# Half-slot tracking of the output weight, and new places for norm sums, pool mixing, first loads and the last norm, in an eight-core decoder step

## The chip, the cores and the metric

One Trainium2 chip, eight cores, one program on all of them. Each core holds one of eight prompts (2048 tokens) and 64 of the 512 sample tokens (16 sequences of 4), and runs the whole four-layer trunk on them; the weights are the same for all, and nothing passes between cores. The metric is the device time of the slowest core in microseconds (us), lower being better. PE is the matmul engine (TensorE), DVE is VectorE, ACT is ScalarE, POOL is GpSimd, SP is the engine that only issues transfers here. A transfer (DMA) is issued from SP's queue or POOL's.

## The reference

Even layers mix tokens with a causal pooling beside a chunked spatial gate, odd layers with a Conformer convolution; a squared-ReLU MLP (FFN) follows each, RMSNorm stands before each, and one more at the end.

```python
def pool_gate_layer(x, hist, p0, g_norm, w_in, pool_w, pool_scale, ln_g, ln_b, w_s, b_s, w_out):
    h = rmsnorm(x, g_norm)
    z = h @ w_in                                     # (B, L, 512 a | 512 u | 512 v)
    a = z[..., :D_POOL]
    uv = jax.nn.gelu(z[..., D_POOL:], approximate=False)
    u, v = uv[..., :D_GMLP], uv[..., D_GMLP:]
    v = layernorm(v, ln_g, ln_b)
    pool_out, new_hist = multiscale_pool(a, hist, p0, pool_w, pool_scale)  # windows 2,4,8,16, minus the token
    gate_out = u * chunk_spatial_gate(v, w_s, b_s)   # causal mixing inside 128-token chunks
    out = jnp.concatenate([pool_out, gate_out], axis=-1) @ w_out
    return x + out, new_hist, v

def sqrelu_ffn(x, g_norm, w1, w2):                   # w1 (1024, 4096), w2 (4096, 1024)
    h = rmsnorm(x, g_norm)
    return x + jnp.square(jax.nn.relu(h @ w1)) @ w2
# per layer: mixer, then sqrelu_ffn; after four layers rmsnorm(x, norm_final)
```

## The kernel before

**Layout.** X holds the activations in f32, channels on partitions, all tokens resident. Tiles are T0 to T3 (512 prompt tokens each, `XT512`) and a sample tile SMP (64 tokens); `XT256` are halves of 256. A holds the normalised activations in bf16. Matmul results go to eight PSUM banks handed out in turn by `bank()`; a bank is free again when its reader on ACT or DVE is done.

**Weights.** `ring` has two slots of 32 KB per partition, and loads go to them in turn. `load_unit` loads a mixer's weight, in parts that matmuls can wait for one at a time (`slot_keys(s, j)`, `NPART`). The claim of every part covers the whole slot. `load_ffn` loads a quarter of the FFN's w1 into a slot's first half (key `("rf", s, 0)`) and of w2 into the second. All these are issued by POOL and change f32 to bf16 on the way.

**Order.** `Sched` records for each key its last writer and its readers; keys whose byte ranges overlap (`place`) count as one another's. From that it writes a semaphore wait ahead of an instruction. Each engine runs its instructions in the order in which the program emits them, so an emission order is also a queue order on each engine.

**The gating mixer, `ab_layer`.** For each tile, `z` runs four v groups (`v_mm`, L639: matmuls, a GELU on ACT at L644 into `vf`, statistics on DVE), `v_root` and `v_norm`, then four a groups (`a_mm`, L681; ACT copies them into `a_ext`), `windows` (POOL sums, which end with a copy of the halo that the next tile needs), and four u groups (`u_mm`, L701; GELU into `u`). The norm of a coming tile is spread through `z` in seven pieces by `ab_norm`: p[0] squares of half the channels (L546), p[1] sums of these on PE (L555) and squares of the rest, p[2] the remaining sums, p[3] root (L563), p[4] reciprocal on DVE (L567), p[5] and p[6] four multiplies each (L331). `pm` (L760) mixes the pooled channels, `gate` (L775, then L792 and L795 on DVE) does the spatial gate, `proj_out` (L343) multiplies by the output weight and adds into X. `u` and `vf` lie in the second half of the slot whose first half holds the output weight. `ab_derive` makes the masked gate weights and biases on DVE (L517 to L534) and PE (L529), and for layer 0 runs before the first tile; for layer 2 in the FFN before.

**The FFN, `ffn_layer`.** Four quarters q; in each, every tile runs H (L392: w1, squared ReLU by ACT L398 and DVE L400) and, one tile later, O (L412: w2; DVE adds into X at L417). The next layer's input weight is loaded in quarter 3, its output weight at the head of the next layer. In the last layer, `final_norm_tile` follows the O of the tile before (L315 squares, L320 sums, L324 root, L325 reciprocal, L1339 multiplies, then a transfer to yT).

**The start.** SP issues the first 256 tokens and the constants; the second 256 wait for the v part of the input weight, T1 for the part with a and u; T2, T3 and SMP follow T1 on the queue.

Of the kernel before, what the change touches and what calls it, by code (L numbers as in the profile page):

```python
# [145 lines left out]
def build_program(depth_run=DEPTH):  # L146
# [120 lines left out]
    NPART = 3  # L267
# [44 lines left out]
    def norm_stats(tl, sq, rt, rstd, pre):  # L312
        n = tl.n
        S.op("act", tl.xk(), [(pre + "sq",)],
             lambda e: e.activation(out=sq[:, :, :n], in_=X[:, :, tl.x0:tl.x0 + n], func=AF.Square))  # L315
        b = bank()

        def mm(e):
            for c in range(8):
                ins = e.matmul(psum[:, b, :n], lhsT=ones_b[:], rhs=sq[:, c, :n], start=(c == 0), stop=(c == 7))  # L320
            return ins
        S.op("pe", [(pre + "sq",), ("ones",)], [("ps", b)], mm)
        S.op("act", [("ps", b), ("eps",)], [(pre + "rt",)],
             lambda e: e.activation(out=rt[:, :n], in_=psum[:, b, :n], func=AF.Sqrt, scale=1.0 / D, bias=eps_t[:, 0:1]))  # L324
        S.op("dve", [(pre + "rt",)], [(pre + "rstd",)], lambda e: e.reciprocal(out=rstd[:, :n], in_=rt[:, :n]))  # L325

# [8 lines left out]
    def proj_out(tl, slot, woff):  # L335
        n = tl.n
        w = rview(slot, woff, 8, D)
        for o in range(8):
# [7 lines left out]
            S.op("pe", tl.ak() + slot_keys(slot), [("ps", b)], mm)  # L346
# [19 lines left out]
    def ffn_layer(layer, next_unit_loader, after_last_O=None, pre_slots=None, tail=None, late=None):  # L366
# [37 lines left out]
        def O(tl, slot, hb):  # L404
            n = tl.n
            w2 = rview(slot, 8192, 8, 1024)
            for o in range(8):
                b = bank()

                def mm(e, o=o, b=b):  # L410
                    for j in range(8):
                        ins = e.matmul(psum[:, b, :n], lhsT=w2[:, j, o * 128:(o + 1) * 128], rhs=hids[hb][:, j, :n],  # L412
                                       start=(j == 0), stop=(j == 7))
                    return ins
                S.op("pe", [("hid", hb, j) for j in range(8)] + [("rf", slot, 1)], [("ps", b)], mm)
                S.op("dve", [("ps", b)] + tl.xk(o), tl.xk(o),
                     lambda e, o=o, b=b: e.tensor_tensor(out=X[:, o, tl.x0:tl.x0 + n], in0=psum[:, b, :n],  # L417
                                                         in1=X[:, o, tl.x0:tl.x0 + n], op=ALU.add))

        tiles = XT512  # L420
# [157 lines left out]
    def ab_layer(i, layer, s_in, s_out):  # L578
# [116 lines left out]
        def u_mm(tl, c):  # L695
# [8 lines left out]
            S.op("pe", tl.ak() + slot_keys(s_in, 1), [("ps", b)], mm)  # L704
# [769 lines left out]
```

How the kernel before makes its waits and increments, by code:

```python
    def _wait(self, e, need):  # L84
        for s, c in need.items():
            if e == "pe" and s == "pe":
                continue
            if self.seen[e].get(s, 0) >= c:
                continue
            self.eng[e].wait_ge(self.sems[s], c)
            self.seen[e][s] = c
# [10 lines left out]
    def op(self, e, reads, writes, fn, after=()):  # L102
        self._wait(e, self._deps(reads, list(writes) + list(after)))
        ins = fn(self.eng[e])
        self.cnt[e] += 1
        ins.then_inc(self.sems[e], 1)
        self._commit([(e, self.cnt[e])], reads, writes)
# [1 line left out]
    def dma(self, q, stream, reads, writes, fn, after=()):  # L109
        qs = (q,) if isinstance(q, str) else q
        names = [stream] if len(qs) == 1 else [stream + e for e in qs]
        need = self._deps(reads, list(writes) + list(after))
        for e, st in zip(qs, names):
            self._sem(st)
            self._wait(e, need)
        turns = Turns([self.eng[e] for e in qs])
        for st, ins in zip(itertools.cycle(names), fn(turns)):
            self.cnt[st] += 16
            ins.then_inc(self.sems[st], 16)
        self._commit([(st, self.cnt[st]) for st in names], reads, writes)
# [166 lines left out]
    def load_unit(parts):  # L288
# [11 lines left out]
                    dst = dst[:, :, lo:hi]  # L300
                S.cnt[st] += 16
                nc.gpsimd.dma_start(out=dst, in_=src).then_inc(S.sems[st], 16)
                S._commit([(st, S.cnt[st])], [], [("ring", s, j)])
```

## Time and profile before

| | us |
|---|---|
| median of three timed runs | 3332.25 |
| fastest and slowest of the three | 3038.87, 3425.47 |
| the profiled execution, its own time | 3043.35 |
| its span, on the slowest core (core 2) | 3042.3 |
| spans of the eight cores | 3000.6 to 3042.3 |
| PE busy | 2814.9 (93%) |
| DVE, ACT, POOL busy | 1604.0, 905.8, 327.0 |

The span runs from the first to the last instruction. Busy PE is not PE at its peak: matmuls are pipelined, and with the granted clock low the same matmul is longer. In the timeline a row gives the start, the length, the engine and line, what is written and read, and in brackets how long the engine had been idle and what released it. The order of stages on core 2: mixer 0 to about 285 us, FFN 0 to 780, convolution 1 to 1040, FFN 1 to 1538, mixer 2 to 1747, FFN 2 to 2240, convolution 3 to 2480, FFN 3 and the last norm to the end.

### The profile page before, as it was taken

Reading aid. Unit: us, or ns where it says so; the run is one execution under the profiler, and the core shown is the slowest. Engines: PE = TensorE matmul, PEld = TensorE weight load, DVE = VectorE, ACT = ScalarE, POOL = GpSimd, SP = SyncE. Lnnn points to the kernel's source line nnn. Section 1 sums busy time; section 2 is a strip of 40 time slices with the busy share of each in tenths; the row PEclk is TensorE's granted clock in tenths of the full one; section 3 lists DMA queues with packets and bytes.
Section 4 is the critical chain, followed back from the end, with each engine's and each line's share of the span. In section 5 each row is a group of like instructions: output and inputs, shape, how many; then the busy total and the mean of one; then the engine's idle time right before and its main releaser. Section 6 shows DMA issues by size and latency. Waiting matters only on the chain.

```text
span 3042.3 us, 47808 instructions; the slowest of 8 cores (3000.6 to 3042.3 us)
## 1 busy us (share of the span) xinstructions
PE 2814.9 (93%) x16592; PEld 1401.1 (46%) x16592; DVE 1604.0 (53%) x2638; ACT 905.8 (30%) x1520; POOL 327.0 (11%) x330
## 2 busy tenths in 40 slices
PE   2888999999997999999978899999999799999995
PEld 1334444444565444444434344444447454444443
DVE  2655644445665774444456574444556577444446
ACT  1432311212456432111233331111235553111122
POOL 0643000000121000000035400000003100000000
PEclk9878999999998999999989999999999899999997
DMA  9005231130204363030210342031221265113002
GB/s 201 10 4 93 42 56 29 28 56 5 47 2 94 50 96 56 1 56 12 45 29 1 58 80 52 6 55 17 40 29 25 43 101 84 28 29 56 1 29 87
DMA packets 138185, 139.37 MB, mean 46 GB/s; under 512 B 54016, under 2 KB 91520, under 8 KB 137856
## 3 DMA queue, kind: packets, MB, share of 16 engines
q0 software_dynamic: 57184, 97.72, 19.4%
q1 hardware_dynamic: 80768, 38.59, 5.8%
q8 instruction: 140, 2.29, 0.3%
q14 instruction: 93, 0.76, 0.1%
HBM read 202.49 MB, written 14.15 MB: 71 GB/s over the span
## 4 chain that ended last, share of the span: by engine, by line
PE 83%; DVE 5%; DMA 4%; ACT 4%; issue 3%; POOL 1%; SPq 0%; DVEq 0%; ACTq 0%; POOLq 0%
PE psum L392 30%; PE psum L412 30%; PE psum L1029 5%; PE psum L1087 4%; PE psum L343 3%; PE psum L681 2%; PE psum L1244 2%; PE psum L701 2%; DMA ring<-ffn_w 1%; ACT ring L1148 1%; DMA ring<-ab_w_in 1%; PE psum L639 1%; DVE ring L1143 1%; DMA X<-xT 1%; PE psum L439 1%
## 5 line engine op out<-in xcount | busy, mean ns | idle before, releaser
L392 PE MATMUL psum<-A,ring 128*128 128x512 bf16 (+1 forms) x5120 | 943.9, 344 | 13.8 <-DVE A L331 9.2
L412 PE MATMUL psum<-work,ring 128*128 128x512 bf16 (+1 forms) x5120 | 931.2, 343 | 9.5 <-DVE work L400 5.9
L398 ACT ACTIVATE work<-psum 128x512 f32<-128x512 f32 (+1 forms) x640 | 334.0, 522 | 1434.6 <-PE psum L392 1376.5
L392 PEld LDWEIGHTS psum<-A,ring 128*128 128x128 bf16 x5120 | 433.8, 98 | 499.1 <-issue 29.4
L412 PEld LDWEIGHTS psum<-work,ring 128*128 128x128 bf16 x5120 | 434.1, 98 | 495.0 <-issue 12.6
L400 DVE TENSOR_TENSOR work<-psum,work 128x512 bf16<-128x512 f32 (+1 forms) x640 | 381.3, 597 | 517.2 <-ACT work L398 469.7
L417 DVE TENSOR_TENSOR X<-psum,X 128x512 f32<-128x512 f32 (+1 forms) x640 | 371.6, 596 | 456.0 <-PE psum L412 455.9
L1029 PE MATMUL psum<-work,ring 128*128 128x512 bf16 x1024 | 241.1, 398 | 28.8 <-DVE work L1043 19.4
L331 DVE SCALAR_TENSOR_TENSOR A<-X,pcols_sb,work 128x256 bf16<-128x256 f32 (+2 forms) x360 | 189.4, 590 | 1.3 <-DVE work L567 0.2
L1029 PEld LDWEIGHTS psum<-work,ring 128*128 128x128 bf16 x1024 | 103.2, 102 | 159.2 <-issue 53.2
L131 POOL DMA_DIRECT2D ring<-ffn_w x32 | 28.2, 885 | 1260.7 <-PE psum L392 769.8
L1087 PE MATMUL psum<-A,work 128*128 128x256 bf16 x1152 | 150.6, 278 | 9.9 <-DVE work L1043 9.5
L343 PE MATMUL psum<-A,ring 128*128 128x512 bf16 (+1 forms) x640 | 127.1, 367 | 0.0
L1087 PEld LDWEIGHTS psum<-A,work 128*128 128x128 bf16 x1152 | 114.2, 100 | 26.8 <-issue 10.9
L727 POOL TENSOR_TENSOR work<-work 128x526 f32<-128x526 f32 (+4 forms) x92 | 101.1, 1099 | 180.6 <-ACT work L693 168.6
L1037 DVE TENSOR_TENSOR A<-psum,work 128x512 bf16<-128x512 f32 x64 | 44.2, 691 | 113.3 <-ACT work L1035 106.2
L348 DVE TENSOR_TENSOR X<-psum,X 128x512 f32<-128x512 f32 (+1 forms) x80 | 47.9, 599 | 98.2 <-PE psum L343 98.1
L989 DVE TENSOR_TENSOR work<-mask_sb,work 128x1152 bf16<-128x1152 bf16 x128 | 96.2, 752 | 0.5
L555 PE MATMUL psum<-work,ones_b 128*128 128x512 bf16 (+2 forms) x104 | 27.1, 393 | 70.6 <-ACT work L546 70.6
L343 PEld LDWEIGHTS psum<-A,ring 128*128 128x128 bf16 x640 | 58.4, 106 | 67.4 <-issue 30.2
L639 PE MATMUL psum<-ring,A 128*128 128x512 bf16 (+1 forms) x272 | 76.1, 443 | 8.5 <-DVE A L331 8.4
L1101 ACT ACTIVATE ring<-psum,pcols_sb 128x256 f32<-128x256 f32 x128 | 60.7, 475 | 65.4 <-PE psum L1091 37.4
(142 smaller groups left out, 1964.0 us busy)
## 6 DMA issues: line engine op xcount, KB each, us to landing
ring<-ffn_w POOLq DMA_DIRECT2D x32, 2048.0 KB, 15.7
ring<-c_w_pw POOLq DMA_DIRECT2D x2, 4096.0 KB, 27.7
yT<-X SPq DMA_DIRECT2D x8, 1024.0 KB, 4.4
X<-xT SPq DMA_DIRECT2D x3, 2048.0 KB, 29.8
ring<-ab_w_in POOLq DMA_DIRECT2D x2, 2048.0 KB, 28.3
ring<-ab_w_out POOLq DMA_DIRECT2D x2, 2048.0 KB, 35.1
A<-A SPq DMA_DIRECT2D x64, 64.0 KB, 3.0
A<-A POOLq DMA_DIRECT2D x64, 64.0 KB, 2.7
```

The costliest lines, as they stand in the source:

```text
L331: lambda e, c=c: e.scalar_tensor_tensor(out=dst_fn(c), in0=X[:, c, tl.x0:tl.x0 + n], scalar=pcols[:, gidx + c:gidx + c + 1], in1=rstd[:, : ...
L343: ins = e.matmul(psum[:, b, :n], lhsT=w[:, k, o * 128:(o + 1) * 128], rhs=At(tl, k), start=(k == 0), stop=(k == 7))
L392: ins = e.matmul(psum[:, b, :n], lhsT=w1[:, k, j * 128:(j + 1) * 128], rhs=At(tl, k), start=(k == 0), stop=(k == 7))
L398: lambda e, b=b, rb=rb: e.activation(out=rb[:, :n], in_=psum[:, b, :n], func=AF.Relu))
L400: lambda e, b=b, rb=rb, j=j: e.tensor_tensor(out=hids[hb][:, j, :n], in0=psum[:, b, :n], in1=rb[:, :n], op=ALU.mult))
L412: ins = e.matmul(psum[:, b, :n], lhsT=w2[:, j, o * 128:(o + 1) * 128], rhs=hids[hb][:, j, :n], start=(j == 0), stop=(j == 7))
L417: lambda e, o=o, b=b: e.tensor_tensor(out=X[:, o, tl.x0:tl.x0 + n], in0=psum[:, b, :n], in1=X[:, o, tl.x0:tl.x0 + n], op=ALU.add))
L639: ins = e.matmul(psum[:m, b, :], lhsT=At(tl, k)[:, sbk * 128:sbk * 128 + m], rhs=w_in[:, k, 1024:1536], start=(k == 0), stop=(k == 7))
L727: lambda e, cur=cur, to=to, sh=sh, lo=lo: e.tensor_tensor(out=sl(to, lo, L), in0=sl(cur, lo, L), in1=sl(cur, lo - sh, L - sh), op=ALU.add))
L989: lambda e: e.tensor_tensor(out=dgs[j], in0=mask4[:].unsqueeze(1).to_broadcast([128, ND, 32, 4]), in1=wP[:, blk].unsqueeze(2).to_broadcast ...
L1029: ins = e.matmul(psum[:, b, :], lhsT=w1[:, k, o + c * 128:o + (c + 1) * 128], rhs=h[:, k, :], start=(k == 0), stop=(k == 7))
L1087: ins = e.matmul(psum[:, b, 0:256], lhsT=dgs[j][:, d], rhs=gluP[:, blk, 8 - d:8 - d + 256], start=(d == 0), stop=(d == ND - 1))
```

## The change

Six edits go together.

1. The output weight is loaded by `load_half`, whose key covers the first half of a slot only. `proj_out` waits for that key; the input weight has four parts (`NPART` = 4) instead of three, as a and u are loaded separately.
2. In the mixer, `pm` of the tile before moves from in front of the a groups to behind them. p[0] of the norm of the coming tile is emitted ahead of the projection that precedes `z`; p[1] comes after the second v group instead of the first, p[2], p[3] and p[4] after the first a group.
3. The sample tile's norm moves from the head of `z(T2)` to before `proj_out(T0)`.
4. In layer 0, only the first 256 tokens are normalised ahead of `z(T0)`; the second 256, and p[0] of T1, come between its second and third v group, p[1] after the fourth. `ab_derive` moves behind `z(T0)`.
5. The second 256 tokens are loaded without a wait; T1 waits for the u part.
6. In the last FFN's quarter 3 the sample tile comes first. The final norm is cut into pieces (`final_pieces`) that are called from inside H of the tile two later; the last O is done in two halves of 256 tokens, with pieces inside. The result goes out in half the channels at a time.

```diff
-    NPART = 3
+    NPART = 4
+    def load_half(src):
+        s = slot_ctr[0] % 2
+        slot_ctr[0] += 1
+        S.place(("half", s), "ring", 2 * s * SLOT, SLOT)
+        S.dma("pool", "d_h%d" % s, [], [("half", s)], lambda e: [e.dma_start(out=rview(s, 0, 8, D), in_=src)])
+        return s
...
-            S.op("pe", tl.ak() + slot_keys(slot), [("ps", b)], mm)
+            S.op("pe", tl.ak() + [("half", slot)], [("ps", b)], mm)
...
+            if q == 3 and last:
+                tiles = [XT512[4]] + XT512[:4]
...
+                if q == 3 and last and ti >= 2:
+                    hooks = final_pieces(tiles[ti - 2], sq, rt, rstd)
                 hb = H(q, tl, slots[q], hooks)
                 if pend is not None:
-                    O(*pend[:3])
-                    if pend[3] == 3 and after_last_O is not None:
-                        if fin_pend:
-                            after_last_O(fin_pend.pop(0), sq, rt, rstd)
-                        fin_pend.append(pend[0])
-                pend = (tl, slots[q], hb, q)
+                    O(*pend)
+                pend = (tl, slots[q], hb)
...
+        if not last:
+            O(*pend)
+            return
+        O(*pend, hooks=final_pieces(XT512[2], sq, rt, rstd), n=256)
+        O(*pend, hooks={2 * j: fn_ for j, fn_ in final_pieces(XT256[6], sq, rt, rstd).items()}, lo=256, n=256)
+        for fn_ in final_pieces(XT256[7], sq, rt, rstd).values():
+            fn_()
...
+        def z(tl, p, pooled_of=None, before=()):
+            for sbk in range(4):
+                for fn_ in before[sbk:sbk + 1]:
+                    fn_()
                 v_mm(tl, sbk, 128)
-                if sbk == 0 and p:
+                if sbk == (3 if before else 1):
                     p[1]()
             v_root(tl)
             v_norm(tl)
-            if mid:
-                mid()
             for c in range(4):
                 a_mm(tl, c)
-                if c == 0 and p:
+                if c == 0:
+                    p[2]()
+                    p[3]()
                     p[4]()
+            if pooled_of:
+                pm(pooled_of)
+            p[5]()
             windows(tl)
             for c in range(4):
                 u_mm(tl, c)
+            p[6]()
...
+        p = ab_norm(T[1], gm)
         if layer == 0:
+            run(ab_norm(XT256[0], gm))
+            q = ab_norm(XT256[1], gm)
+            z(T[0], p, None, [lambda: None, lambda: None, lambda: (run(q), p[0]())])
             ab_derive()
+        else:
+            p[0]()
+            z(T[0], p)
         gate(T[0])
-        z(T[1], [ab_norm(T[2], gm)], lambda: pm(T[0]))
+        p = ab_norm(T[2], gm)
+        p[0]()
+        z(T[1], p, T[0])
+        run(ab_norm(SMP, gm))
+        p = ab_norm(T[3], gm)
+        p[0]()
         proj_out(T[0], s_out, 0)
         gate(T[1])
-        z(T[2], [ab_norm(SMP, gm), ab_norm(T[3], gm)], lambda: pm(T[1]))
+        z(T[2], p, T[1])
+        p = ab_norm(T[0], PC_NFFN + layer * 8)
+        p[0]()
         proj_out(T[1], s_out, 0)
         gate(T[2])
         z_sample()
-        z(T[3], [ab_norm(T[0], PC_NFFN + layer * 8)], lambda: pm(T[2]))
+        z(T[3], p, T[2])
...
-                (0, (8, 1536), wv[:, :, 0:1024], (0, 1024)),
+                (0, (8, 1536), wv[:, :, 0:512], (0, 512)),
+                (0, (8, 1536), wv[:, :, 512:1024], (512, 1024)),
...
+    def final_pieces(tl, sq, rt, rstd):
+        subs = [tl] if tl.n <= 256 else [XT256[tl.x0 // 256], XT256[tl.x0 // 256 + 1]]
...
+        a = subs[0]
+        if len(subs) == 1:
+            return {0: lambda: sqr(a), 1: lambda: root(a), 2: lambda: app(a, 0), 3: lambda: app(a, 4)}
+        b_ = subs[1]
+        return {0: lambda: sqr(a), 2: lambda: root(a), 3: lambda: (app(a, 0), sqr(b_)), 4: lambda: app(a, 4),
+                5: lambda: root(b_), 6: lambda: app(b_, 0), 7: lambda: app(b_, 4)}
...
-    load_x(1, XT256[1], slot_keys(0, 0))
-    load_x(2, XT512[1], slot_keys(0, 1))
+    load_x(1, XT256[1], [])
+    load_x(2, XT512[1], slot_keys(0, 2))
...
-            s_out = load_unit(unit_w(w_out_d[i]))
+            s_out = load_half(w_out_d[i].rearrange("(kc p) n -> p kc n", p=128))
```

`final_pieces` makes squares (`sqr`, ACT), sums, root and reciprocal (`root`) and four multiplies with their transfer (`app`) callable one by one; the number before each is the group of H or O ahead of which it is emitted.

## Rows read from the trace of the kernel before

**Rows 1.** Page, first part: PE's busy time, share, instructions.

```profile
PE 2814.9 (93%) x16592; PEld 1401.1 (46%) x16592; DVE 1604.0 (53%) x2638; ACT 905.8 (30%) x1520; POOL 327.0 (11%) x330
```

**Rows 2.** Chain of work at the start: start us, length us, what.

```profile
3.96 35.61 DMA ring<-ab_w_in
...
39.63 23.02 DMA X<-xT
```

**Rows 3.** Timeline of the start: start, length, instruction, [idle before, releaser].

```profile
53.16 0.68 DVE L517 TENSOR_TENSOR work<-work 128x512 bf16<-128x512 bf16 x1
...
54.62 0.69 DVE L523 TENSOR_TENSOR work<-work 128x512 bf16<-128x512 f32 x1
...
80.55 3.34 DVE L567 RECIPROCAL work<-work 128x512 f32<-128x512 f32 x1
...
83.99 9.27 DVE L331 SCALAR_TENSOR_TENSOR A<-X,pcols_sb,work 128x512 bf16<-128x512 f32 x8
...
93.51 3.51 PE L639 MATMUL psum<-ring,A 128*128 128x512 bf16 x8 [4.55 <-DVE A L331]
```

**Rows 4.** Timeline of PE in mixer 0: first and last of five waits.

```profile
107.01 0.57 PE L760 MATMUL psum<-work,ring 128*128 128x512 bf16 x1 [1.83 <-POOL work L738]
...
222.42 9.87 PE L681 MATMUL psum<-A,ring 128*128 128x512 bf16 x32 [2.18 <-ACT work L563]
```

**Rows 5.** Timeline of all engines, FFN 1 to mixer 2.

```profile
1520.63 2.03 PE L392 MATMUL psum<-A,ring 128*128 128x64 bf16 x64
...
1538.18 1.89 PE L639 MATMUL psum<-ring,A 128*128 128x512 bf16 x8
...
1539.01 0.88 POOL L302 DMA_DIRECT2D ring<-ab_w_out  x1 [99.42 <-DVE X L417]
...
1553.92 1.28 ACT L644 ACT_TABLE_LOAD   x1 [28.50 <-DMA ring<-ab_w_out]
...
1557.76 1.86 PE L555 MATMUL psum<-work,ones_b 128*128 128x512 bf16 x4 [11.65 <-ACT work L546]
...
1578.97 3.18 PE L639 MATMUL psum<-ring,A 128*128 128x512 bf16 x8 [3.82 <-DVE A L331]
```

**Rows 6.** The same timeline: first and last POOL step of T0's windows.

```profile
1563.92 1.06 POOL L727 TENSOR_TENSOR work<-work 128x526 f32<-128x526 f32 x1 [23.86 <-ACT work L693]
...
1592.21 0.51 POOL L752 COPY work<-work 128x60 f32<-128x60 f32 x1
```

**Rows 7.** Timeline of PE in mixer 2: first and last of five waits.

```profile
1592.23 0.59 PE L760 MATMUL psum<-work,ring 128*128 128x512 bf16 x1 [2.52 <-POOL work L738]
1592.61 8.39 PE L681 MATMUL psum<-A,ring 128*128 128x512 bf16 x32
...
1692.10 7.07 PE L681 MATMUL psum<-A,ring 128*128 128x512 bf16 x32 [2.54 <-ACT work L563]
```

**Rows 8.** Timeline of all engines in FFN 3's last quarter.

```profile
2877.37 13.98 PE L392 MATMUL psum<-A,ring 128*128 128x512 bf16 x64
...
2995.18 15.43 PE L412 MATMUL psum<-work,ring 128*128 128x512 bf16 x64 [5.95 <-DVE work L400]
...
3011.95 1.90 ACT L315 ACTIVATE work<-X 128x2048 bf16<-128x2048 f32 x1
...
3014.08 3.26 DVE L1339 SCALAR_TENSOR_TENSOR X<-X,pcols_sb,work 128x256 f32<-128x256 f32 x8
```

**Rows 9.** Page, DMA issues: count, KB, median us to landing.

```profile
yT<-X SPq DMA_DIRECT2D x1, 256.0 KB, 3.8
```

**Rows 10.** Busy time by stretch, core 2: PE, PEld, DVE, ACT, POOL, clock, DMA.

```profile
100.00:190.00 90.00, 83.70 (x328) 34.47 (x326) 52.28 (x74) 32.23 (x46) 51.46 (x45) 0.79 0.00 1
335.00:700.00 365.00, 364.14 (x2034) 172.04 (x2033) 160.26 (x279) 72.62 (x134) 4.37 (x5) 1.00 0.21 36
```

**Rows 11.** The same view, core 1.

```profile
100.00:190.00 90.00, 80.44 (x440) 37.61 (x437) 61.94 (x88) 34.39 (x48) 54.76 (x47) 0.98 0.00 1
```

**Rows 12.** Cores: span and mean granted clock.

```profile
core 1: 3020.0 us, clock 0.971
core 2: 3042.3 us, clock 0.962
```

More of the change, by code:

```diff
@@ L310, in rview @@
         return ring[:, s, off:off + k * n].rearrange("p (k n) -> p k n", n=n)
[L312 to L325, printed above, removed]
     def norm_apply(tl, rstd, gidx, dst_fn, dst_keys_fn, rkey, chunks=range(8)):
@@ L364, in ffn_preload, with ffn_layer @@
         return [load_ffn_unit(unit(0)), load_ffn_unit(unit(1))]
[L366 removed]
+    def ffn_layer(layer, next_unit_loader, last, pre_slots, tail=None, late=None):
         hid0 = wbuf(("hid", 0), 16384, [8, 512], BF16, 8)
@@ L402, in H, with O @@
             return hb
-        def O(tl, slot, hb):
-            n = tl.n
+        def O(tl, slot, hb, hooks=None, lo=0, n=None):
+            n = n or tl.n
+            x0 = tl.x0 + lo
+            xk = tl.xk if n == tl.n else XT256[x0 // 256].xk
             w2 = rview(slot, 8192, 8, 1024)
             for o in range(8):
+                if hooks and o in hooks:
+                    hooks[o]()
                 b = bank()
@@ L415, in O @@
                 S.op("pe", [("hid", hb, j) for j in range(8)] + [("rf", slot, 1)], [("ps", b)], mm)
[L416 to L420, printed above, removed]
+                S.op("dve", [("ps", b)] + xk(o), xk(o),
+                     lambda e, o=o, b=b: e.tensor_tensor(out=X[:, o, x0:x0 + n], in0=psum[:, b, :n],
+                                                         in1=X[:, o, x0:x0 + n], op=ALU.add))
         slots = [None] * 4
@@ L1330, in build_program, with sqr, root, mm @@
     ydma = [0]
-    def final_norm_tile(tl, sq, rt, rstd):
-        subs = [tl] if tl.sample else [XT256[tl.x0 // 256], XT256[tl.x0 // 256 + 1]]
-        for st in subs:
-            n = st.n
-            norm_stats(st, sq, rt, rstd, "f_")
-            for c in range(8):
+    def final_pieces(tl, sq, rt, rstd):
+        subs = [tl] if tl.n <= 256 else [XT256[tl.x0 // 256], XT256[tl.x0 // 256 + 1]]
+        got = {}
+        def sqr(st):
+            S.op("act", st.xk(), [("f_sq",)],
+                 lambda e: e.activation(out=sq[:, :, :st.n], in_=X[:, :, st.x0:st.x0 + st.n], func=AF.Square))
+        def root(st):
+            n = st.n
+            b = bank()
+            def mm(e):
+                for c in range(8):
+                    ins = e.matmul(psum[:, b, :n], lhsT=ones_b[:], rhs=sq[:, c, :n], start=(c == 0), stop=(c == 7))
+                return ins
+            S.op("pe", [("f_sq",), ("ones",)], [("ps", b)], mm)
+            S.op("act", [("ps", b), ("eps",)], [("f_rt",)],
+                 lambda e: e.activation(out=rt[:, :n], in_=psum[:, b, :n], func=AF.Sqrt, scale=1.0 / D, bias=eps_t[:, 0:1]))
+            S.op("dve", [("f_rt",)], [("f_rstd",)], lambda e: e.reciprocal(out=rstd[:, :n], in_=rt[:, :n]))
+        def app(st, c0):
+            for c in range(c0, c0 + 4):
@@ L1342, in final_norm_tile @@
             ydma[0] += 1
-            S.dma("sp", "d_y%d" % (ydma[0] % 4), st.xk(), [],
-                  lambda e, st=st, n=n: [e.dma_start(out=yv[:, :, st.x0:st.x0 + n], in_=X[:, :, st.x0:st.x0 + n])])
+            S.dma("sp", "d_y%d" % (ydma[0] % 4), [k_ for c in range(c0, c0 + 4) for k_ in st.xk(c)], [],
+                  lambda e: [e.dma_start(out=yv[:, c0:c0 + 4, st.x0:st.x0 + st.n],
+                                         in_=X[:, c0:c0 + 4, st.x0:st.x0 + st.n])])
+        a = subs[0]
@@ L1380, in build_program @@
                 tail = {0: p[0], 2: p[1], 4: p[2], 5: p[3], 6: p[4], 7: p[5]}
-        ffn_layer(layer, next_loader, final_norm_tile if last else None, pre_slots=pre, tail=tail, late=late)
+        ffn_layer(layer, next_loader, last, pre, tail, late)
     S.final_wait("sp")
```

42 lines of the change are left out of this document (9 added, 33 removed).

## The prediction

> **What bounds the kernel now.** I read the page first, then the cores, the chain, and the timelines of four stretches. The page shows the matmul engine (PE) busy for 93% of the span [rows 1]: at most 7% can come from closing its gaps, and the change takes no matmul away. So the question is which gaps lie where it acts: the start, the gating mixers of layers 0 and 2, and the end.
>
> The start is a chain of transfers: the token tile T1 (2 MB) is issued only behind the input weight, at 39.63 us, and lands at 62.65 [rows 2]. Then T1's norm sets the pace: a reciprocal at 80.55, eight VectorE (DVE) multiplies ending at 93.26, and T1's first matmul at 93.51 [rows 3]. Inside mixer 0, PE waits five times for pooling, squares or roots; the first and last of these are shown [rows 4]. Mixer 2 has the same five [rows 7] and a larger one ahead of them: PE idles 11.65 us because ScalarE (ACT) stands still until the output weight has landed, whose load was issued behind the FFN's last matmul [rows 5]. At the end, norm sums stand between matmuls and the norm's chain runs alone [rows 8].
>
> The profiled execution took 3043.35 us (span 3042.3). That is 0.15% above the fastest of the three timed runs and 8.7% below their median of 3332.25, so the forecast is for executions like the profiled one. A measurement of this kernel can tell about 2% from no change, here 61 us.
>
> **Part 1, the output weight as half a slot (mixer 2).** Before, its load claims the whole slot, so it waits for the FFN's last O matmul and issues at 1539.01; u and vf lie in that slot's second half and so wait for the landing, and the first GELU's table load starts at 1553.92 [rows 5]. After, the load claims the w1 half, which is free when the sample tile's last H ends at 1522.66, 16 us sooner; vf shares the w2 half and waits for the last O only. With the first v group running from 1538.18 [rows 5], the table load can start near 1540.1. Behind it lies the chain that led to T1 in 1578.97 - 1553.92 = 25.05 us: GELUs, statistics, roots, the reciprocal and the multiplies. It keeps its members (one copy of an a group comes in, waiting squares go out), so T1 starts near 1565.2, **13.8 us** sooner. PE's own work in between (four v, four a and four u groups of 6.9 each, by the 32 matmuls in 7.07 of [rows 7], sums 1.7 and the gate 0.9) ends at 1561.5, so DVE still sets T1's start, and some 3.7 us of PE idling stays. What is late next is POOL: its window sums for one tile run from 1563.92 to 1592.7 [rows 6], 28.8 us, and move with the start.
>
> **Part 2, pool mixing behind the a projection, squares one step earlier, the sample norm ahead of the projection.** The five waits are 1.83 (first) to 2.18 (last) in mixer 0, together 10.5 us [rows 4], and 2.52 to 2.54 in mixer 2, together 12.1 [rows 7]. Pool mixing now comes one set of a groups (6.9 us) later than it did, more than PE waited for POOL. The a group that waited for a root had been given the bank of the norm sums; now the root is issued behind the first a copy and that bank comes round later. The squares are issued ahead of a 13.8 us projection. Added price one: the copy of the next tile's first a group on ACT must wait for POOL's halo copy, the last step of the window sums. In mixer 2 that ends near 1579 against a copy ready near 1576: 3 us on ACT with the root and reciprocal queued behind it. PE has the a groups in other banks and a projection's 13.8 us cover the multiplies, so I take nothing, at most 3 us a mixer. Price two: the sample norm's sums now wait for the last u GELU and a square, an estimate of 1.3 us a mixer. Matmuls that ran at half speed after a wait come back: the a groups of T1 took 8.39 against 7.07 [rows 7], 1.3 us, and I allow 2.6 in mixer 2 and 0.8 in mixer 0 for all. Sum: **10.0 us in mixer 0, 13.4 in mixer 2**; bounds 7 and 13, 10 and 16.
>
> **Part 3, first tokens and weights in parts.** The second 256 tokens no longer wait for the v weights and share the engines with them; the a and u weights become two loads. The same bytes lie ahead of T1, so I leave its landing at 62.65, bounds 3 us either way. All four v groups of T0, not one, now stand before T1's sums in PE's order and run in the dead time. After the landing: first squares to 64.8, a table load and two GELUs, second squares to 69.2, roots and T0's normalisations to 74.0, reciprocal 3.34 to 77.4, eight multiplies of 9.27 in all to 86.6. The derivation of the gate weights, 2.2 us of DVE (53.16 to 55.3, four instructions [rows 3]), was hidden in the wait for T1; now it has lost that cover and stands ahead of the gate: 88.8, its matmuls and the gate's 91.0. T1 starts at 91.2 for 93.51: **2.3 us**, bounds -1 and 5.
>
> **Part 4, the last norm in pieces, sample tile first.** Before, from T0's last H at 2877.37 to the end are 164.9 us. After: H and O of the sample tile 6.3, seven H or O sets of 13.8 [rows 8], norm sums 3.7, so O of T3 begins near 2984, and the 5.95 us wait before it (2995.18 [rows 8]) is gone. There DVE takes over. In T3's first half it has eight additions and sixteen multiplies of 0.41 (3.26 for eight [rows 8]) and two reciprocals of 1.75, 13.4 us against PE's 7; with 3.4 us before the first root they end 16.8 us in. Then squares of 1.9 while PE idles 7 us and slows; the second half's last addition comes 29.2 us in. The last 256 tokens run alone: squares 2.0, sums 1.8, root 0.5, reciprocal 1.8, multiplies 3.3, transfer 4.0 (3.8 [rows 9]): 42.6 us in. End 3026.6 for 3042.3: **15.7 us**, bounds 10 (that much more idling of PE) and 18 (PE stays fast).
>
> **Sum.** 13.8 + 10.0 + 13.4 + 2.3 + 15.7 = 55.2, and 3043.35 - 55.2 = **2988 us**. With the low ends (10 + 7 + 10 - 1 + 10 = 36) 3007, with the high ends (15 + 13 + 16 + 5 + 18 = 67) 2976.
>
> **The clock.** The slowest core had a granted clock of 0.79 from 100 to 190 us and 1.00 in FFN 0 [rows 10], while its neighbour had 0.98 in the first stretch [rows 11]. 0.79 lies between the two levels of 1.2 and 2.4 GHz; before it, PE had idled for T1 and then begun dense work. Core 2's span is 22.3 us above core 1's [rows 12]. The change removes neither that idling nor the dense work, so I leave the spell in.
>
> **Rivals.**
> A, the sum holds with the clock as profiled: 2988, own range 2976 to 3007. Chance 0.45.
> B, the sum holds and no spell of low clock falls on the slowest core: 22 us less, and the waits of mixer 0, not stretched over, were longer to begin with: 2964. For it: core 1 had none. Chance 0.25.
> C, the small engines take the gain back: with POOL's 28.8 us and DVE's norm as a chain from tile to tile, the root held behind the halo copy becomes the wait that pool mixing was; only mixer 2's start and the end are gained, 13.8 + 15.7: **3014**. Against it: a projection of 13.8 us stands between tiles. Chance 0.20.
> E, part 1 does not do what it says, since some earlier user of the first half still holds the load or the GELU: 2988 + 14 = **3002**. The claims in the code speak against it. Chance 0.06.
> D, slower: the low clock outlasts mixer 0. At 0.79 each us of dense matmuls costs 1/0.79 - 1 = 0.27 us more; FFN 0 has 364 us of them in one window [rows 10]. The gain is gone after 55/0.27 = 205 us and 2% is lost after 430, about one FFN phase: **3104** or more. Against it: the FFN ran at 1.00. Chance 0.04.
>
> **How the numbers follow.** The prediction is A's 2988. About a quarter of A lies below 2982 (0.98 of 3043), which with B makes 0.36; I say faster 0.40, as A stands so near that line. Slower is D, 0.04; the rest, 0.56, is the same. The range reaches from B's lower part to C, 2955 to 3014.
>
> **What would show it.** Right: in mixer 2 the output weight issues about 16 us before the FFN's last O ends and no GELU waits for it; T1's first v group starts some 27 us after T0's (40.8 before); between T1 and T3 no wait over 1.5 us on PE for POOL or a root; O of T3 starts some 43 us before the end. Wrong: new PE waits on ACT copies that POOL released; T1 landing after 66 us; the last squares more than 32 us after O of T3 began; a granted clock near 0.8 in an FFN window.

## The result and the profile after

| | before | after |
|---|---|---|
| timed runs, us | 3038.87 to 3425.47, median 3186.43 of 4 | 2961.23 to 2963.85, median 2962.78 of 4 |
| profiled execution, us | 3043.35 | 2962.09 |
| slowest core's span, us | 3042.3 (core 2) | 2960.9 (core 4) |

The ratio of after to before is 0.9746, with a 95% interval of 0.9723 to 0.977: faster by 2.5%. (Executions that ran long, with cores at a lower mean clock than the others, as low as 0.80, are left out of this ratio and of every range below.) The ratio is not like with like, though: the executions of before in it had, by their clocks or their times, the spell of low granted clock that the prediction describes, and the four of after had not. Like with like, the gain is 1.9 to 2.0% (after_again, below).

The page, the spans and the busy time by stretch of the kernel after, for cores 2 and 4:

```profile
PE 2774.3 (94%) x16656; PEld 1398.1 (47%) x16656; DVE 1621.7 (55%) x2646; ACT 907.4 (31%) x1522; POOL 334.9 (11%) x332
...
core 2: 2950.3 us, clock 0.974
...
core 4: 2960.9 us, clock 0.974
...
100.00:190.00 90.00, 85.02 (x468) 40.06 (x466) 70.92 (x94) 42.23 (x67) 57.25 (x56) 0.98 0.02 4
```

The last row is core 2. It answers to [rows 10]: there 0.79, here 0.98. No core of this execution has the spell of low clock. So core 2 before and core 4 after are not alike, and the stages are compared on core 4, which had no spell in either:

```profile
core 4: 3016.5 us, clock 0.973
```

(the kernel before). From 3016.5 to 2960.9 are **55.6 us**, for a predicted 55.2. By stage on core 4: T1's first v group in mixer 0 moved by 0.1 us, the rest of mixer 0 by 15.8, mixer 2's start by 10.9, the rest of mixer 2 by 12.9, the last quarter by 14.8; the remaining 1 us or so lies in between.

**The start**, timeline of core 4, after:

```profile
43.95 23.83 SPq L131 DMA_DIRECT2D X<-xT  x4
...
65.97 1.91 ACT L544 ACTIVATE work<-X 128x2048 bf16<-128x2048 f32 x1 [24.28 <-DMA X<-xT]
...
77.37 3.33 DVE L565 RECIPROCAL work<-work 128x512 f32<-128x512 f32 x1
80.80 9.61 DVE L324 SCALAR_TENSOR_TENSOR A<-X,pcols_sb,work 128x512 bf16<-128x512 f32 x8
...
93.03 1.01 PE L527 MATMUL psum<-work 128*128 128x128 bf16 x8 [7.14 <-DVE work L521]
...
95.54 4.01 PE L637 MATMUL psum<-ring,A 128*128 128x512 bf16 x16
```

The first row is the issue of T1, with T2, T3 and the sample tile right behind it on the queue. Two rows of the kernel before, on the same core, answer to T1's landing and to its v group:

```profile
64.52 1.91 ACT L546 ACTIVATE work<-X 128x2048 bf16<-128x2048 f32 x1 [15.37 <-DMA X<-xT]
...
95.65 3.19 PE L639 MATMUL psum<-ring,A 128*128 128x512 bf16 x8 [4.56 <-DVE A L331]
```

T1 landed 1.45 us later (65.97 for 64.52), and the chain behind it was 1.56 shorter (29.57 for 31.13). On this core nothing is left. The landing differs from core to core by more than that: 58.4 to 66.1 us before, 59.7 to 66.0 after.

**Mixer 0**, waits of PE on core 4. Before, the five waits that [rows 4] showed the ends of on core 2, and the start of FFN 0:

```profile
109.16 0.38 PE L760 MATMUL psum<-work,ring 128*128 128x512 bf16 x1 [2.38 <-POOL work L738]
...
144.70 1.02 PE L555 MATMUL psum<-work,ones_b 128*128 128x512 bf16 x4 [2.06 <-ACT work L546]
155.13 7.07 PE L681 MATMUL psum<-A,ring 128*128 128x512 bf16 x32 [2.49 <-ACT work L563]
...
197.06 1.87 PE L555 MATMUL psum<-work,ones_b 128*128 128x512 bf16 x4 [3.32 <-ACT work L546]
209.90 7.07 PE L681 MATMUL psum<-A,ring 128*128 128x512 bf16 x32 [2.54 <-ACT work L563]
...
265.80 1.89 PE L392 MATMUL psum<-A,ring 128*128 128x512 bf16 x8 [1.48 <-DMA ring<-ffn_w]
```

After:

```profile
120.56 0.28 PE L553 MATMUL psum<-work,ones_b 128*128 128x64 bf16 x4 [1.14 <-ACT work L544]
...
249.86 3.54 PE L385 MATMUL psum<-A,ring 128*128 128x512 bf16 x8 [2.25 <-DMA ring<-ffn_w]
```

All five are gone: 12.8 us. The 1.14 is the sample norm's new wait, and FFN 0 waits a little longer for its weight than it did. The rest is seen in PE's busy time from T1's first v group to FFN 0 (before, then after: stretch, length, PE busy, clock, DMA):

```profile
95.65:265.80 170.15, 146.55 (x785) 0.93 0.13 26
95.54:249.86 154.32, 141.13 (x786) 0.96 0.16 28
```

Of the 15.8 us, 10.4 are idle time and 5.4 are busy time: the same matmuls took less, at a mean granted clock of 0.96 for 0.93.

**Mixer 2's start**, timeline of core 4, after, answering to [rows 5]:

```profile
1483.36 0.89 POOL L131 DMA_DIRECT2D ring<-ab_w_out  x1 [82.86 <-DVE work L393]
...
1498.27 3.62 PE L637 MATMUL psum<-ring,A 128*128 128x512 bf16 x16
...
1500.35 1.28 ACT L642 ACT_TABLE_LOAD   x1 [14.83 <-PE psum L637]
...
1526.70 5.19 PE L637 MATMUL psum<-ring,A 128*128 128x512 bf16 x16 [4.93 <-DVE A L324]
```

The load is issued 14.9 us ahead of the first v group, and the first GELU waits for that group alone. T1 follows T0 by 28.43 us (39.37 on this core before). DVE sets T1's start, as forecast.

**The end**, after, answering to [rows 8]:

```profile
2904.40 15.72 PE L409 MATMUL psum<-work,ring 128*128 128x512 bf16 x80
2921.43 1.03 PE L1348 MATMUL psum<-work,ones_b 128*128 128x256 bf16 x8 [1.31 <-ACT work L1340]
...
2937.41 1.87 PE L1348 MATMUL psum<-work,ones_b 128*128 128x256 bf16 x8 [6.93 <-ACT work L1340]
2939.07 7.35 PE L409 MATMUL psum<-work,ring 128*128 128x256 bf16 x48
2950.02 1.86 PE L1348 MATMUL psum<-work,ones_b 128*128 128x256 bf16 x8 [3.60 <-ACT work L1340]
```

The first row holds T2's O (64 matmuls, 13.8 us) and the beginning of T3's, which therefore starts at 2918.2, 42.7 us ahead of the end. PE then idles 6.93 us for squares that wait for DVE.

### The profile page after: what moved, and what is told of

Read it like the earlier page. It is cut to its first block, busy times and chain, and to the rows that moved or that the text cites. A ratio compares the mean times of both kernels' runs of the same rounds, so it can differ in the third digit from the quotient of the medians.

```text
span 2960.9 us, 47953 instructions; the slowest of 8 cores (2948.6 to 2960.9 us)
## 1 busy us (share of the span) xinstructions
PE 2774.3 (94%) x16656; PEld 1398.1 (47%) x16656; DVE 1621.7 (55%) x2646; ACT 907.4 (31%) x1522; POOL 334.9 (11%) x332
## 4 chain that ended last, share of the span: by engine, by line
PE 85%; DVE 5%; DMA 3%; ACT 3%; issue 2%; DVEq 0%; POOL 0%; SPq 0%; ACTq 0%; POOLq 0%
PE psum L385 31%; PE psum L409 30%; PE psum L1032 5%; PE psum L1090 4%; PE psum L336 3%; PE psum L1247 2%; PE psum L637 2%; PE psum L679 1%; PE psum L699 1%; DMA ring<-ab_w_in 1%; DMA ring<-ffn_w 1%; ACT ring L1151 1%; DVE A L324 1%; DVE ring L1146 1%; PE psum L437 1%
## 5 line engine op out<-in xcount | busy, mean ns | idle before, releaser
L385 PE MATMUL psum<-A,ring 128*128 128x512 bf16 (+1 forms) x5120 | 941.9, 344 | 13.5 <-DVE A L324 8.8
L409 PE MATMUL psum<-work,ring 128*128 128x512 bf16 (+2 forms) x5184 | 931.1, 340 | 3.6 <-DVE X L414 3.5
L414 DVE TENSOR_TENSOR X<-psum,X 128x512 f32<-128x512 f32 (+2 forms) x648 | 372.1, 589 | 446.1 <-PE psum L409 445.9
L324 DVE SCALAR_TENSOR_TENSOR A<-X,pcols_sb,work 128x256 bf16<-128x256 f32 (+2 forms) x360 | 199.7, 617 | 1.3 <-DVE work L565 0.2
L1090 PE MATMUL psum<-A,work 128*128 128x256 bf16 x1152 | 149.8, 277 | 10.8 <-DVE work L1046 10.4
L336 PE MATMUL psum<-A,ring 128*128 128x512 bf16 (+1 forms) x640 | 117.6, 348 | 0.0
L637 PE MATMUL psum<-ring,A 128*128 128x512 bf16 (+1 forms) x272 | 70.5, 418 | 27.3 <-DMA ring<-ab_w_in 14.9
L913 DVE SCALAR_TENSOR_TENSOR work<-X,pcols_sb,work 128x512 bf16<-128x512 f32 x64 | 70.8, 1160 | 0.0
L1110 DVE CAST work<-ring 128x256 bf16<-128x256 f32 x128 | 38.2, 298 | 54.3 <-ACT ring L1104 51.9
```

What stands on the lines that cost most here:

```text
L324: lambda e, c=c: e.scalar_tensor_tensor(out=dst_fn(c), in0=X[:, c, tl.x0:tl.x0 + n], scalar=pcols[:, gidx + c:gidx + c + 1], in1=rstd[:, : ...
L336: ins = e.matmul(psum[:, b, :n], lhsT=w[:, k, o * 128:(o + 1) * 128], rhs=At(tl, k), start=(k == 0), stop=(k == 7))
L385: ins = e.matmul(psum[:, b, :n], lhsT=w1[:, k, j * 128:(j + 1) * 128], rhs=At(tl, k), start=(k == 0), stop=(k == 7))
L414: lambda e, o=o, b=b: e.tensor_tensor(out=X[:, o, x0:x0 + n], in0=psum[:, b, :n], in1=X[:, o, x0:x0 + n], op=ALU.add))
L637: ins = e.matmul(psum[:m, b, :], lhsT=At(tl, k)[:, sbk * 128:sbk * 128 + m], rhs=w_in[:, k, 1024:1536], start=(k == 0), stop=(k == 7))
L1090: ins = e.matmul(psum[:, b, 0:256], lhsT=dgs[j][:, d], rhs=gluP[:, blk, 8 - d:8 - d + 256], start=(d == 0), stop=(d == ND - 1))
```

## The experiments

All ranges are of executions without the spell, unless it is named; the per-core clocks tell which is which. Most executions with it stand 19 to 26 us above the others of their kernel, three 33 to 41. The experiments were made in three sessions, each with the kernel before run alongside. In the first (one_half, one_head, one_mix, one_tail) the kernel before stood at 3018.2 to 3024.1 without the spell (12 executions) and at 3039.9 to 3047.3 with it (10).

**one_half: part 1 alone**

```diff
-            s_out = load_unit(unit_w(w_out_d[i]))
+            s_out = load_half(w_out_d[i].rearrange("(kc p) n -> p kc n", p=128))
...
-            S.op("pe", tl.ak() + slot_keys(slot), [("ps", b)], mm)
+            S.op("pe", tl.ak() + [("half", slot)], [("ps", b)], mm)
```

> The kernel before with one edit: the output weight is loaded as half a slot. All else as before. Theory Sum (each edit gives what the prediction priced it at): about 13 us of 3040, so 3027 if one core still has a slow-clock spell in mixer 0; in mixer 2 T1's first v group starts 27 to 28.5 us behind T0's (39 to 41 before). Rival 'still held': the load or the GELU still waits, 3040. On the clock, theory Start (the spell hangs on how matmuls begin after the first loads) and theory Mixer (it hangs on the gaps inside mixer 0) both expect a granted clock near 0.8 from 100 to 190 us on at least one core, as this edit touches neither; theory Chance expects it in some executions only, whatever the kernel.

Measured: 3006.3 to 3010.0 (6), 12 us less than before; with the spell 3028.6 and 3031.1. Ratio 0.9941 (0.9897 to 0.9984). Part 1 is worth a little less than its 13.8, and in mixer 2 T1 follows T0 by 27.55 us (1512.10 to 1539.65 on core 4), as Sum had it. Six of the eight executions have no core with the spell, which neither Start nor Mixer allows.

**one_head: part 3 alone**

```diff
-            for st in (XT256[0], XT256[1]):
-                for fn_ in ab_norm(st, gm):
-                    fn_()
-            ab_derive()
-        z(T[0], [ab_norm(T[1], gm)])
+            run(ab_norm(XT256[0], gm))
+            q = ab_norm(XT256[1], gm)
+            z(T[0], p, None, [lambda: None, lambda: None, lambda: (run(q), p[0]())])
+            ab_derive()
```

with the four-part input weight and the loads of the first tokens as in the change.

> The kernel before with the edits of the start alone: input weight in four parts, the second 256 tokens loaded without a wait and normalised between v groups of T0, gate weights derived behind T0's z. The mixer order, output weight and last norm are as before. Theory Sum: 0 to 2 us, 3038 to 3040 with a spell. Theory Start: no core below 0.95 from 100 to 190 us, and so the slowest core loses the 22 us that the spell cost it: 3016. Theory Mixer: spell stays, 3039.

Measured: 3032.3 to 3035.7 (5), 14 us **more** than before; with the spell 3059.8. Ratio 1.002 (0.9975 to 1.0066), in which before has its executions with the spell. Start's 3016 is out as well as Sum. The timeline of core 2, a core without the spell, shows why:

```profile
57.29 1.28 ACT L670 ACT_TABLE_LOAD   x1 [42.41 <-DMA ring<-ab_w_out]
...
60.76 1.01 PE L581 MATMUL psum<-work,ones_b 128*128 128x256 bf16 x4 [31.63 <-ACT work L572]
...
103.80 2.80 PE L665 MATMUL psum<-ring,A 128*128 128x512 bf16 x7
```

With the claim on the whole slot, the first GELU of layer 0 waits for the output weight just as in mixer 2 [rows 5], and the second 256 tokens' squares are now queued behind that GELU on ACT. Nothing in the forecast said so; half_head, below, tests it.

**one_mix: part 2 alone**

```diff
-            if mid:
-                mid()
             for c in range(4):
                 a_mm(tl, c)
-                if c == 0 and p:
+                if c == 0:
+                    p[2]()
+                    p[3]()
                     p[4]()
+            if pooled_of:
+                pm(pooled_of)
```

and p[0] ahead of each projection, p[1] after the second v group, the sample norm ahead of `proj_out(T0)`.

> The kernel before with the mixer edits alone, in both mixers: pool mixing behind the a groups, squares one step earlier, sums later, sample norm before the first projection. Theory Sum: 10 us in mixer 0 and 13.4 in mixer 2, so 3017 with the spell. Rival C (ACT and POOL take it back): 3035 or more. Theory Start: spell stays, granted clock near 0.8 on some core, 3017. Theory Mixer: no spell, 3040 - 23 - 22 = 2995.

Measured: 2988.9 to 2992.7 (4), 30 us less; with the spell 3015.0 to 3024.2 (4). Ratio 0.992 (0.9873 to 0.9967). Forecast for part 2 were 23.4. Rival C is out, and so is Mixer, as half of the executions have the spell. In the profiled one it lies elsewhere than in [rows 10], in FFN 0 on core 4 (busy time by stretch):

```profile
260.00:335.00 75.00, 73.16 (x295) 32.54 (x300) 47.00 (x80) 21.81 (x30) 0.00 (x0) 0.81 0.36 56
...
400.00:700.00 300.00, 297.53 (x1637) 141.08 (x1665) 122.92 (x208) 58.05 (x106) 3.50 (x4) 1.00 0.23 36
```

**one_tail: part 4 alone**

```diff
+            if q == 3 and last:
+                tiles = [XT512[4]] + XT512[:4]
...
+                if q == 3 and last and ti >= 2:
+                    hooks = final_pieces(tiles[ti - 2], sq, rt, rstd)
```

> The kernel before with the last norm in pieces and the sample tile first in the last quarter; nothing else. Theory Sum: 15.7 us, 3024 with a spell; the time from the sample tile's last H to the end is 149 us instead of 165. Rival 'DVE takes it back': under 5 us, 3036. On the clock all theories but Chance expect the spell to be there as before.

Measured: 3001.8 to 3006.1 (5), 16 us less; with the spell 3028.0. Ratio 0.9926 (0.988 to 0.9972). The term was 15.7.

The four add up to 12 - 14 + 30 + 16 = 44 us, while the whole gives 58 (3020.5 to 2962.5): parts 1 and 3 are not independent. The three without part 3 add up to the 58.

**half_head: parts 1 and 3** (the diffs of one_half and one_head together)

> Only parts 1 and 3: the half slot and the start in parts. Alone and without the spell, part 1 stood at 3008.9 and part 3 at 3034.6, for 3020.5 of the kernel before. Theory Interaction (part 3 alone loses because ACT's first GELU, with the claim on the whole slot, waits for the output weight to land, and the second tokens' norm is now queued behind that GELU; the half slot takes this wait away): 3005 to 3010 without the spell, no GELU waiting for the output weight near 57 us, T1's first v group at 95 to 96 us. Theory Additive (part 3 costs 14 us by itself, in any company): 3020 to 3025, T1's first v group after 102 us.

Measured: 3003.4 to 3007.6 (5; before alongside 3019.3 to 3022.9); with the spell 3026.8 and 3046.6. Interaction holds: the 14 us are gone, and part 3 on top of part 1 is worth some 3, though one_half was run in another session. The first GELU, which now waits for its v group alone, and T1's v group on core 1:

```profile
31.98 1.28 ACT L670 ACT_TABLE_LOAD   x1 [14.73 <-PE psum L665]
...
95.31 2.82 PE L665 MATMUL psum<-ring,A 128*128 128x512 bf16 x8
```

**no_head: the kernel after without part 3** (the diff of one_head reversed)

> The changed kernel without part 3: first tokens and weights loaded as before, everything else as changed. Theory Interaction: with the half slot the start in parts is worth about nothing, so 2960 to 2965 without the spell, T1's first v group at 95 to 96 us. By the term of the prediction (2.3 us): 2964 to 2966. Theory Additive: 14 us less than the changed kernel, near 2948.

Measured: 2961.4 and 2965.0, as the kernel after; with the spell 2999.0. Ratio 0.9849 (0.9787 to 0.9911), the spell included. Two executions can't tell 0 from 2.3 us, but Additive (2948) is out. On core 4 T1's v group begins at 95.52, in the kernel after at 95.54; over the eight cores at 87.1 to 97.0, and 89.3 to 95.5. Nothing here shows that part 3 buys anything.

**after_again: the kernel after in more executions**

> The changed kernel itself, in more executions. Theory Chance (the spell of low granted clock in 100 to 190 us belongs to the execution and not to the kernel): part of the executions near 2962 with a clock of 0.98 in 100 to 190 us on every core, and a part, perhaps a third to a half, 20 to 25 us longer, at 2982 to 2987, with a pair of cores at a mean clock about 0.01 lower. Theory Tied (the combined change takes the spell away, which no part did alone): every undisturbed execution within 3 us of 2962.

Measured: 2961.9, 2962.5 and 2962.6; with the spell 2981.2 and 2983.1. Ratio 0.9824 (0.9792 to 0.9856), the spell included on both sides. The profiled execution is one with the spell (its time 2981.2; spans, and core 4's busy time by stretch):

```profile
core 4: 2980.0 us, clock 0.965
core 5: 2975.2 us, clock 0.964
...
100.00:190.00 90.00, 87.58 (x351) 37.37 (x357) 63.03 (x79) 35.02 (x47) 49.34 (x42) 0.80 0.00 1
```

Chance holds: the changed kernel has the spell too, on another pair of cores. Like with like, the change gives 3020 to 2962 without it and 3043 to 2982 with it, 58 to 61 us or 1.9 to 2.0%.

**late_der: what sets T1's landing** (the kernel after, with)

```diff
-        load_x(t + 1, XT512[t], [])
+        load_x(t + 1, XT512[t], XT512[1].xk())
...
-            s_out = load_half(w_out_d[i].rearrange("(kc p) n -> p kc n", p=128))
+            s_out = load_half(w_out_d[i].rearrange("(kc p) n -> p kc n", p=128), XT512[1].xk() if layer == 0 else ())
...
             run(ab_norm(XT256[0], gm))
+            ab_derive()
             q = ab_norm(XT256[1], gm)
             z(T[0], p, None, [lambda: None, lambda: None, lambda: (run(q), p[0]())])
-            ab_derive()
```

> The changed kernel with two edits more at the start: T2, T3, the sample tile and layer 0's output weight are issued only when T1 has landed, and the gate weights are derived ahead of T0's v groups. Theory Shared (T1 lands at 66 us because five transfers share the DMA engines with it; with it alone behind the input weight it comes much sooner, and T1's norm, which sets the first v group of T1, moves with it): T1 lands at 48 to 55 us, T1's first v group starts at 78 to 86 instead of 95.5, and without the spell the time is 2945 to 2953, as T2 and T3 still land before their norms. Theory Chain (something else sets T1's v group, the a and u weights or ACT's queue; only the derivation's 3 us of cover come back): 2957 to 2961. Theory Given back (T2 or the output weight now comes too late in the mixer): 2962 or more, with a PE or ACT wait for one of them between 90 and 130 us.

Measured: 2944.7 to 2948.3 (4), 16 us less than after; ratio to before 0.9755 (0.974 to 0.9769). Timeline of core 5:

```profile
41.99 21.17 SPq L131 DMA_DIRECT2D X<-xT  x4
...
51.16 1.91 ACT L544 ACTIVATE work<-X 128x2048 bf16<-128x2048 f32 x1 [9.30 <-DMA X<-xT]
...
76.04 6.54 PE L637 MATMUL psum<-ring,A 128*128 128x512 bf16 x16 [4.63 <-DVE A L324]
...
232.95 3.18 PE L385 MATMUL psum<-A,ring 128*128 128x512 bf16 x8 [2.87 <-DMA ring<-ffn_w]
```

Shared holds: on the slowest core of each kernel (4 after, 5 here) T1 is used 9.2 us after its issue instead of 22.0, and lands 14.8 us sooner; over the eight cores the landing is at 43.9 to 51.8 us instead of 59.7 to 66.0. Its v group starts 19.5 sooner, ahead of the 78 to 86 that Shared gave. The other 4.7 are the derivation's place: in the kernel after, T1's v group starts 5.1 us behind the last multiply (90.41), with the derivation and the gate in front of it, and here 0.3 behind. 16.9 us are left at FFN 0 (249.86 to 232.95), where PE waits for a weight, and 16 at the end. How the 16 are split between the loads and the derivation was not run.

**one_pm and one_sq: part 2 in two pieces.** One moves `pm` alone; the other moves squares, sums and roots as in one_mix, with `pm` and the sample norm left.

> The kernel before with one piece of part 2: pool mixing behind the a projection. On core 4 of the kernel before, in mixer 0, PE waits 2.38 us for POOL, 2.06 and 3.32 for squares, 2.49 and 2.54 for roots. Theory Separate (each move takes away its own waits): the POOL wait is gone from both mixers and the other four stay, about 5 us and 1 of slowed matmuls, 3013 to 3017 without the spell (before: 3018 to 3024). Theory Bank (the root waits come from the bank that pool mixing's place hands to the a group): the root waits go too, 10 us more, 3003 to 3008. Theory Nothing (the halo copy behind POOL takes it back): 3019 or more.

> The kernel before with the other piece of part 2: squares one step earlier and roots behind the first a copy, pool mixing and the sample's norm left in place. Theory Separate: square and root waits gone from both mixers (10.4 and 10 us), the POOL wait stays at 2.4, with 4 us of slowed matmuls 2995 to 3000 without the spell; with the pool mixing piece it sums to the 31 us that part 2 alone showed. Theory Coupled (PE now comes to pool mixing sooner, and its wait for POOL grows by what the squares gave): 3006 to 3014, with a POOL wait of 5 us or more in each tile step. Theory Bank: root waits stay, 3005 to 3010.

Measured: one_pm 3000.9 to 3006.5 (4), one_sq 3016.9 to 3024.7 (9), before alongside 3020.9 to 3024.0 (6): 19 us less, and some 2 less, which can't be told from none. Ratios 0.9941 (0.9921 to 0.996) and 0.9994 (0.9982 to 1.0007). PE's waits between tiles in mixer 0 on core 4, for one_pm (the sample tile's 128x64 matmuls left out):

```profile
138.13 1.02 PE L581 MATMUL psum<-work,ones_b 128*128 128x512 bf16 x3 [2.06 <-ACT work L572]
...
187.83 1.06 PE L581 MATMUL psum<-work,ones_b 128*128 128x512 bf16 x4 [2.77 <-ACT work L572]
```

and for one_sq:

```profile
98.05 0.38 PE L786 MATMUL psum<-work,ring 128*128 128x512 bf16 x1 [1.04 <-POOL work L764]
...
103.37 5.34 PE L707 MATMUL psum<-A,ring 128*128 128x512 bf16 x23 [2.35 <-ACT work L589]
...
147.68 3.14 PE L707 MATMUL psum<-A,ring 128*128 128x512 bf16 x7 [5.07 <-ACT work L589]
...
200.59 6.97 PE L707 MATMUL psum<-A,ring 128*128 128x512 bf16 x24 [3.61 <-ACT work L589]
```

Bank holds for one_pm: the root waits went with the POOL wait, and only the squares' two are left. Counting `bank()` in the code says why. The norm sums take bank b, three v groups b+1 to b+3, four pool groups b+4 to b+7, and with eight banks the first a group gets b again, which ACT's root has not read yet. With `pm` behind, the a groups get b+4 to b+7. For one_sq all three theories missed: the root waits neither went nor stayed, they grew (5.0 us to 11.0 in mixer 0). The sums come one group later there, so the second a group gets their bank, and the root is issued only behind the first a copy. Coupled expected the wait for POOL to grow; it fell to 1.04. The two pieces alone sum to 21 us, and one_mix gave 30. But one_mix moves the sample's norm too, which neither piece does, so how much of the 9 us comes from that, and how much from the earlier squares paying once `pm` is out of the way, was not run.

**w1_first: the wait that late_der ran into** (late_der, with one edit more)

```diff
-        return [load_ffn_unit(unit(0)), load_ffn_unit(unit(1))]
+        s = load_ffn(None, 0, unit(0))
+        load_ffn(s, 1, unit(0), [("rf", s, 0)])
+        return [s, load_ffn_unit(unit(1))]
```

where the list is what the load waits for.

> late_der with one edit more: the second half of FFN 0's and FFN 2's first weight unit is issued only when the first half has landed. In late_der the first matmul of FFN 0 waits 2.87 us for its weight on core 5, the weight's two halves having been issued together 18.5 us before it. Theory Shared: the first half lands some 7 us sooner, the wait is gone, the matmuls behind it run at full speed, 2 to 4 us in each of the two FFN starts on the slowest cores: 2938 to 2943 without the spell (late_der 2944.7 to 2948.3). Theory Not it: the slowest core is set elsewhere, 2944 to 2948. Theory Second half late: O of the first tile waits for the second half, 2946 or more.

Measured: 2940.9 to 2942.3 (4); ratio to before 0.9734 (0.9715 to 0.9753). It is the fastest kernel here, 5 us below late_der (run in another session) and 21 below after. Seven cores start FFN 0 without a wait; the first matmul on core 6, the slowest, still has one (the issues of the first half and of the second, and the matmuls):

```profile
217.75 0.98 POOL L131 DMA_DIRECT2D ring<-ffn_w  x1 [8.95 <-PE psum L336]
...
235.34 1.89 PE L387 MATMUL psum<-A,ring 128*128 128x512 bf16 x8 [1.84 <-DMA ring<-ffn_w]
...
235.82 2.63 POOL L131 DMA_DIRECT2D ring<-ffn_w  x3 [17.09 <-DMA ring<-ffn_w]
```

Shared's time holds, and the eight matmuls behind the wait take 1.89, for 3.18 in late_der and 3.54 in the kernel after. Its mechanism holds only in part: the first half does not land 7 us sooner. From its issue to the issue of the second half, which waits for it, are 13.8 to 18.1 us over the eight cores; in late_der, where PE's wait shows the landing (six cores), they are 16.5 to 18.6.

## Why the prediction was right or wrong

**The step that failed is "The clock".** The forecast reasoned that "the change removes neither that idling nor the dense work, so I leave the spell in", and so chose A (2988) over B (2964). The reasoning took the spell for a consequence of the kernel's work. It is one of the execution: beside the experiments the kernel before runs without it in 25 executions and with it in 13; the kernel after, with its first four executions, runs without it in 7 and with it in 2; and the cores that have it change. The profiled execution of before had it, and by their times so had two timed ones (3038.87, 3040.62); all four runs of after had not. Of the 81 us between the profiled executions, 22 are the spell [rows 12] and the rest the change. The rows of before spoke for that: core 1 did the same work without the spell [rows 11]. That alone decided between "about the same" and "faster": with the spell in both kernels 3043 became 2982, near A's 2988, and without it in both 3020 became 2962, each about 2%. So the sizes were forecast and the draw was not: that the first executions of before had the spell and those of after had not was luck, and B, with the spell absent in 7 of 9, was given too small a chance.

**Sum: right in size.** 55.2 forecast, 55.6 on core 4, 58 between slowest cores. Its parts:

| term | forecast | core 4 | alone, slowest core |
|---|---|---|---|
| part 1, mixer 2's start | 13.8 | 10.9 | 12 |
| part 2, mixer 0 | 10.0 | 15.8 | |
| part 2, mixer 2 | 13.4 | 12.9 | both mixers 30 |
| part 3, the start | 2.3 | 0.1 | -14; on part 1 some 3; in the whole about 0 |
| part 4, the end | 15.7 | 14.8 | 16 |

**Part 1** was sized from core 2's 40.8 us between T0's and T1's v group; core 4 had 39.37, and the new distance is 28.43 instead of 27, PE idling 4.93 for DVE and not 3.7. What it does in layer 0 was missed: there the GELU waited for the same claim, which the kernel before hid and part 3 alone laid open (one_head, half_head).

**Part 2, mixer 0, was mis-sized.** Its five waits were read on the core with the spell, 10.5 us; on core 4, without it, they are 12.8 [rows 4 against the rows of core 4 above]. And 0.8 us were allowed for matmuls that run slowly after a wait. What came back of these is 5.4 us: the same matmuls were busy 146.55 us before and 141.13 after (core 4, above). Rival C fell: price one, the halo copy, made no PE wait, and nothing between T1 and T3 waits over 1.5 us. Price two, 1.3 us, was 1.1. The step about the bank of the norm sums was right, and was worth more than it said: it carries the root waits, and while pool mixing stays in its place the earlier squares bring some 2 us, which can't be told from none (one_sq).

**Part 3** had its chain about right (28.55 us from T1's landing to its v group forecast, 29.57 measured). Its landing, "the same bytes lie ahead of T1, so I leave its landing at 62.65, bounds 3 us either way", was read on core 2. On core 4 it went from 64.52 to 65.97, inside the bounds, and the two together took the 2.3 us away. What the forecast left out is what lies beside T1, not ahead of it: with the output weight, T2, T3 and the sample tile issued later, T1 landed at 51.16 (late_der).

**Part 4** was right in its steps: O of T3 42.7 us ahead of the end (42.6), PE idle for 6.93 (7).

**Rivals.** B came out, at 2962 for 2964. E is excluded by the GELU's row at 1500.35. What D feared, a low clock in FFN 0, did occur: one_mix has 0.81 there. But the clock was back at 1.00 from 400 us on, and the price was 24 to 33 us, not 60. The rule that the prediction weighed (the Trainium skill, TensorE: Matmul & The Clock Gate, Seeing it yourself) gives 13/16, 0.81, as the low clock. The 0.80 and 0.81 above agree with that figure. That it takes the whole die did not hold in [rows 10] and [rows 11], where two cores of one die stand at 0.79 and 0.98. That it lasts as long as the load did not hold in one_mix, where the clock is back while PE is busy for 297.53 of 300 us.

## What to carry to other kernels

Before a profile's clock goes into a forecast, look whether all cores show it: what two cores have and their neighbours lack, on the same work, is not the kernel's doing, and stages are best compared on a core that is undisturbed in both. Single edits that pass through one queue or one set of banks don't add: the output weight's claim, harmless at the start, cost 14 us once another edit queued a norm behind it, and the earlier squares alone brought next to nothing, as the waits for roots grew from 5.0 to 11.0 us. When a first tile's landing sets the start, delay what shares the transfer engines with it before rearranging the work behind it: 16 us for two added waits and a moved derivation, where part 3 brought none.

## What the runs showed of the hardware

The spell of low clock (0.79 to 0.81 in the rows above) came on two cores that are neighbours in number (0 and 1, 2 and 3, 4 and 5 or 6 and 7) or on two such pairs at once, in 15 of 47 executions of the kernels before and after, and cost these 19 to 26 us. The profiles show it at 100 to 190 us in before and after_again, and from 260 to 335 us, in FFN 0, in one_mix and one_tail (0.81, two cores) and one_head (0.82, all four cores of a die). What starts it was not found: the third session's 23 executions (one_pm, one_sq, w1_first and before) had none. T1 (2 MB) needed 23.02 us to land with other loads beside it [rows 2]. On the slowest cores it was used 22.0 us after its issue with T2, T3, the sample tile and the output weight beside it, and 9.2 us after it when these waited.
